# A wait ahead of each weight request: the block three ahead in line must have landed

## The diff under test

Ahead of the request of block n, from block 19 on (`N_MK` is 16), SyncE waits until block n - 3 has landed.

```diff
+MOST = 3
...
             def load_block(n):
                 before = [m for m in range(n) if slot_of(m) == slot_of(n)]
                 if before:
                     wait_used(eng, before[-1])
                 elif slot_of(n) >= RING:
                     for signal, count in extra[slot_of(n) - RING][1]:
                         eng.wait_ge(signal, count)
+                if n >= N_MK + MOST:
+
+                    wait_raw(eng, n - MOST)
                 eng.dma_start(raw(n), wblk[n]).then_inc(raw_loaded[slot_of(n)], 16)
```

## The computation

```python
def _layer(x, k_past, v_past, past_len, h0, conv_prev, mem_k, mem_v, lp):
    h = _rmsnorm(x, lp['g_mix'])
    q, k, v, u = split(h @ lp['w_in'])          # four parts of width 512
    ...
    o_sb = _stick_breaking(q, k_all, v_all, q_pos, k_pos, lp['sb_bias'])
    o_ssm, h_last = _s5(u, h0, ..., lp['w_glu'], lp['b_glu'])
    mix = concat(_rmsnorm(o_sb), _rmsnorm(o_ssm))
    x = x + mix @ lp['w_out']
    x = x + _mem_attend(_rmsnorm(x, lp['g_mem_q']), mem_k, mem_v, lp['w_mq'], lp['w_mo'])
    f, conv_state = _conv_ffn(_rmsnorm(x, lp['g_ffn']), conv_prev, lp['w_gate'], lp['w_up'],
                              lp['conv_w'], lp['conv_b'], lp['w_down'])   # hidden width 2816
    return x + f, k, v, h_last, conv_state
```

## The kernel as it stood

| | before |
|---|---|
| median of 3 runs, us | 325.25 (325.02 to 326.41) |
| the profiled execution's own time, us | 324.36 |
| its span on the slowest core, us | 322.6 (cores: 318.0 to 322.6) |
| PE / PEld busy, us | 301.4 / 265.1 |
| VectorE / ScalarE busy, us | 207.9 / 165.9 |
| HBM read, MB | 73.13 |
| mean rate over the span, GB/s | 235 |
| granted TensorE clock | 0.992 |

### Profiler output for the unedited kernel

The page is one execution under the profiler, slowest core; times in us unless marked ns, Lnnn a source line. Parts: engine busy times, 40 slices in busy tenths (PEclk is TensorE's granted clock), DMA queues, the critical chain, the costliest instruction groups (busy, mean ns, idle before and its releaser), DMA issues.

```text
span 322.6 us, 9610 instructions; the slowest of 8 cores (318.0 to 322.6 us)
## 1 busy us (share of the span) xinstructions
PE 301.4 (93%) x4138; PEld 265.1 (82%) x4138; DVE 207.9 (64%) x563; ACT 165.9 (51%) x314; POOL 9.5 (3%) x25
## 2 busy tenths in 40 slices
PE   8999999999999989999999999989989899988982
PEld 6979999988999879999999898779867677666750
DVE  6889796779999977825814231601676667666582
ACT  4797999468492857873522121120554444442464
POOL 1001000200005010000000000000000000000000
PEclk9999999999999989999999999999999999999998
DMA  7994035910227999999925999998999999999801
GB/s 171 316 326 155 3 80 109 304 40 2 68 65 219 294 328 246 250 250 321 350 88 167 282 328 346 344 357 242 299 353 322 342 334 310 326 336 332 325 17 35
DMA packets 25030, 75.66 MB, mean 235 GB/s; under 512 B 5096, under 2 KB 7288, under 8 KB 24604
## 3 DMA queue, kind: packets, MB, share of 16 engines
q1 hardware_dynamic: 24590, 73.86, 73.1%
q0 software_dynamic: 320, 1.05, 1.0%
q10 hardware_dynamic: 78, 0.13, 0.1%
HBM read 73.13 MB, written 0.87 MB: 229 GB/s over the span
## 4 chain that ended last, share of the span: by engine, by line
PE 74%; DMA 16%; ACT 3%; issue 3%; DVE 2%; SPq 2%; DVEq 0%
PE aux L785 10%; DMA w_raw<-in 10%; PE pj L785 8%; PE pj L635 7%; PE pj L629 7%; PE pj L631 6%; PE pj L630 6%; PE pj L637 6%; PE pj L636 6%; DMA x_under<-in 6%; PE aux L735 2%; PE aux L859 1%; PE aux L884 1%; PE aux L873 1%; PE pj L832 1%
## 5 line engine op out<-in xcount | busy, mean ns | idle before, releaser
L629 PE MATMUL pj<-h_hi,w_hi 128*128 128x260 f32 x128 | 37.5, 293 | 0.6 <-DVE uT L1591 0.4
L631 PE MATMUL pj<-h_hi,w_lo 128*128 128x260 f32 x128 | 36.2, 282 | 0.0
L630 PE MATMUL pj<-h_lo,w_hi 128*128 128x260 f32 x128 | 36.1, 282 | 0.0
L1163 ACT ACTIVATE w_hi<-w_raw 128x1024 fp32r<-128x1024 f32 x25 | 26.3, 1055 | 13.1 <-PE pj L631 7.2
L629 PEld LDWEIGHTS pj<-h_hi,w_hi 128*128 128x128 f32 x128 | 24.1, 188 | 2.4 <-issue 1.7
L630 PEld LDWEIGHTS pj<-h_lo,w_hi 128*128 128x128 f32 x128 | 24.1, 188 | 0.3 <-issue 0.2
L631 PEld LDWEIGHTS pj<-h_hi,w_lo 128*128 128x128 f32 x128 | 24.1, 188 | 0.0
L1520 DVE TENSOR_TENSOR w_lo<-w_raw,w_hi 128x1024 fp32r<-128x1024 f32 x19 | 23.1, 1217 | 1.3 <-ACT w_hi L1163 1.1
L1427 ACT ACTIVATE mt_u<-mt_u 128x3 f32<-128x3 f32 x22 | 4.4, 201 | 28.2 <-DVE mt_u L1963 28.2
L635 PE MATMUL pj<-w_hi,h_hi 128*128 128x256 f32 x64 | 18.4, 288 | 0.0
L637 PE MATMUL pj<-w_hi,h_lo 128*128 128x256 f32 x64 | 18.0, 281 | 0.0
(11 more groups left out here) (405 smaller groups left out, 839.5 us busy)
## 6 DMA issues: line engine op xcount, KB each, us to landing
w_raw<-in SPq DMA_DIRECT2D x57, 512.0 KB, 11.7
h_under<-in SPq DMA_DIRECT2D x20, 512.0 KB, 15.5
x_under<-in SPq DMA_DIRECT2D x16, 512.0 KB, 15.5
spare<-in SPq DMA_DIRECT2D x10, 512.0 KB, 16.0
k_after<-in SPq DMA_DIRECT2D x8, 512.0 KB, 14.7
v_after<-in SPq DMA_DIRECT2D x8, 512.0 KB, 14.9
cmat<-in SPq DMA_DIRECT2D x6, 512.0 KB, 16.6
x<-in SPq DMA_DIRECT2D x4, 520.0 KB, 9.0
```

What stands on the lines that cost most here:

```text
L629: pe.matmul(out, s_hi, m_hi_, start=first, stop=False)
L630: pe.matmul(out, s_hi, m_lo_, start=False, stop=False)
L631: ins = pe.matmul(out, s_lo, m_hi_, start=False, stop=last)
L1163: nc.scalar.activation(w_pair(n)[0], raw(n), ACT.Copy).then_inc(hi_done, 1)
```

## Timing with the edit

Change in run time: +5.2%.

| | before | after |
|---|---|---|
| median, us | 325.83 (4 runs) | 342.94 (4 runs) |
| ratio, 95% interval | 1 | 1.0518 [1.0485, 1.0551] |
| span of the profiled execution, us | 322.6 | 340.6 (cores: 330.2 to 340.6) |
| PE / VectorE / ScalarE busy, us | 301.4 / 207.9 / 165.9 | 306.6 / 207.4 / 165.5 |
| HBM read, MB | 73.13 | 73.13 |

Slower by 17.1 us, with the same work and the same bytes.

The account below looks back on a forecast made before the run. Weight arrival was taken to bound the feed-forward part: 52 blocks at 0.083 us more each add 4.3 us, earlier delays mostly vanish and the end stays. Likeliest 329.5 us, 8 in 10 between 324.6 and 340.

Parts of the forecast that it names:

- Arrival of the weights bounds the feed-forward part: From 225 to 305 us: three blocks take 4.75 us to arrive, against near 3.6 us of matrix work.
- The test: a block must land within 3 x 1.58 = 4.75 us, or the rate falls: Feed-forward part, three blocks under way: landing later than 4.75 us after request lowers the rate; margin +0.7 to -0.5 us.
- The round trip in the loaded stretch is 5.0 us: Feed-forward part: 1.67 us a block instead of 1.58, costing 4.3 us over the 52 blocks from 225 to 307 us.
- The highest price that was reckoned: Same 52 blocks: a round trip of 5.3 us, the quickest in the burst at 170 us, would cost 9.5 us.
- Delays ahead of the feed-forward part mostly vanish in idle DMA time: Before 225 us: delays mostly vanish in SyncE's 12.0 us slot wait, though engines idled only about 1.5 us around it.
- What follows the last weights stays at about 15 us: Kernel end: the work behind the last weight block keeps its length of about 15 us.
- The rival, that short queues hold all cores at a higher rate: Feed-forward part: near 342 GB/s shrinks 82 us by 3%, to about 322.7 us total; faster by over 0.5%: 0.14.

## Afterwards

### Why the time rose by 17 us where 4 were forecast

The main cause: the wait lets no more than three 512 KB blocks be under way, and one takes 5.7 us from request to landing (its round trip), so weights arrive in the feed-forward part at 279 GB/s instead of 331 on the slowest core (mean of the eight cores 284 instead of 324). Their arrival then bounds every core: from 225 us on, weight transfers take 78 to 94 us of each core's chain. The same wait with another number of blocks under way gave 220 GB/s with two (393.8 us), 313 with four (326.5 us) and 325 with six (327.0 us). The cause is shown by these runs, since nothing but the number differs.

- *Arrival of the weights bounds the feed-forward part.* Right for the kernel after and for the end of the slowest core before. With the wait on the feed-forward blocks alone the kernel took 339.09 us, 13.3 of the 17.1 us. But before, from 225 us on, only three of the eight cores had weight transfers in the chain that ended last; on the other five it ran through TensorE. This agrees with four blocks under way costing nothing, with a mean rate of 320 against 324 GB/s.
- *The test: a block must land within 3 x 1.58 = 4.75 us, or the rate falls.* Right as a rule. 5.7 us with three under way is over the line and slower; 6.7 us with four, which allows 6.3 us, is just over the line and nearly full.
- *The round trip in the loaded stretch is 5.0 us.* This is the step that failed. It was placed between 4.0 to 4.5 us, which are blocks requested alone in a quiet stretch, and 5.3 us, the quickest of a burst. It measured 5.7 us, above both (5.3 to 5.7 us on the eight cores). Because the cost is the excess over 4.75 us, 0.7 us more of round trip made it four times as large: 5.7 / 3 - 1.58 = 0.32 us a block instead of 0.08, and over the 52 blocks that arrive from 225 to 307 us, 52 x 0.32 = 16.6 us instead of 4.3. That 16.6 us comes so near the measured 17.1 is partly luck, as it takes the rates of the slowest core. By the means of the eight cores, the 27.3 MB of 52 blocks at 284 instead of 324 GB/s cost 11.9 us, and the 1.7 MB missing at 225 us (below) another 6 us, near 18 us in all (estimates). The highest price that was reckoned, 9.5 us at 5.3 us, still took a minimum for a typical value; the median of that same burst was 7.9 us, but with five blocks requested in 3 us, so it could not serve as it stood either. The rows of that trace could not give the number; at most its direction was there: 4.1 us alone, and more in the burst.
- *Delays ahead of the feed-forward part mostly vanish in idle DMA time.* Right only by itself: with the wait on the blocks ahead of the feed-forward part alone the kernel took 324.34 us (ratio 0.9961 [0.9928, 0.9993]). In the kernel after this is the second term that was put too low: with both parts held back, 1.7 MB were missing at 225 us (0 to 225 us at a mean of 211 instead of 219 GB/s), against 0.9 MB with the feed-forward blocks alone held back, and the last 3.8 us appeared. The idle time, 7.6 us from 165 to 175 us and 1.5 us from 215 to 225 us on the slowest core, can be spent once; the forecast spoke of the 1.5 us alone.
- *What follows the last weights stays at about 15 us.* Right: 15.3 us in both.
- *The rival, that short queues hold all cores at a higher rate.* Not seen: over the eight cores the mean was 320 GB/s with four and 325 with six under way, against 324 before, and no kernel with a cap on all blocks was faster.

That a loaded memory lengthens the round trip is what the Trainium skill states ("DMA: Bandwidth & Descriptors", Latency and other measured facts): the wait for the memory grows under high load, and with it the fixed part of each transfer. The traces agree as far as they go: 4.1 us for a block alone in a quiet stretch, 4.8 us in the loaded one with one other under way. How much of the rest is the core's own blocks ahead of it and how much is the traffic of the other seven cores was not separated by any run, and stays open.

### What to carry to other kernels

Ahead of a stretch that transfers bound, a cap on what is under way keeps the rate only if cap x bytes / rate reaches the round trip measured at that very depth, not that of a lone transfer; a cap one block higher here (four instead of three) missed this by 0.4 us and cost nothing. The cost is an excess over a threshold, so when the margin is within the scatter of the rows, forecast a wide range to the slow side. Do not count requests: with two blocks' bytes under way, loading each block in two halves doubled the requests and lost another 29 us (393.8 to 422.7 us). And compare rates over all cores: the slowest core alone made four under way look 5% slower than before, where the mean of eight says 1%.

### What the runs showed of the hardware

- The time to landing rises while the engines are not yet full: 4.1 us for a block alone (three requests in a quiet stretch), 4.8 and 5.7 us with two and three under way in the loaded one (220 and 279 GB/s), and 6.7 us with four (313 GB/s), where a block's own share at the full rate is 1.58 us.
- The DMA share overstates how full the engines are when few transfers are under way. The kernel after shows 0.95 at 290 GB/s and 0.90 at 245 GB/s where full engines moved 331, and the kernel with two blocks under way 0.75 at 232 GB/s, which is 0.70 of 331. The rate is the number to read.
- A request took SyncE 0.33 us with a short queue. Late in the kernel before, with about 12 blocks under way, most took over 1.0 us and the longest 3.9 us. The DMA share was 0.99 to 1.01 there, so this probably held nothing up.
- The granted TensorE clock fell in some of the stretches in which TensorE waited: 0.66 on average from 285 to 295 us, where it was busy 6.8 of 10 us, so part of the stretch ran at 1.2 GHz instead of 2.4; the kernel before has 1.00 there. From 265 to 275 us the kernel after kept 1.00 with 7.0 of 10 us busy. The mean clock on the profiled core was 0.992 before, 0.967 with three under way, 0.935 with two. It explains little of the time, as the chain runs through transfers there.
